# Values with tokens on the partitions, ki and key head 0 taken in x's order, the halo in plain float32, and a ring that grows from nine buffers to nineteen

### Which function is being tuned?

```python
h = _rmsnorm(x, norm1)                                  # x: 512 tokens x 2048, float32
proj = einsum('bsd,de->bse', h, w_in)                   # weights float32
u_pool, c_b, c_c, c_x, q, k, v, qi, ki, wi, gates = split(proj)
a = _multiscale_pool(u_pool, pool_w, pool_scale)        # trailing windows 2, 4, 8, 16: needs earlier tokens
b = _short_conv(c_b, c_c, c_x, conv_w)                  # z = c_c * c_x; 3 taps: needs z of 2 earlier tokens
q = _rmsnorm(q per head, q_gain); k = _rmsnorm(k per head, k_gain)
c = _sparse_attention(q, k, v, qi, ki, wi, topk=128)    # 8 heads of 128, keys and values of all tokens
merged = sigmoid(gates[0])*(a@w_pool_out) + sigmoid(gates[1])*(b@w_conv_out) + sigmoid(gates[2])*(c@w_attn_out)
x = x + merged @ w_o
f = square(relu(_rmsnorm(x, norm2) @ w_ff1))            # 2048 -> 8192
x = x + f @ w_ff2                                       # 8192 -> 2048
```

### What does the change do?

The stream is rewritten in finer slots: a unit of keys is taken in four quarters (512 columns of the buffer, split one at a time, four split parts in place of three of twice the size). ki and key head 0 are interleaved by quarters in the order in which x's four chunks land, ahead of everything else. Values are made in two groups of 512 columns (four heads each): for each of 16 feature tiles k, four blocks of 128 tokens of x's high and low parts are stationary and the 512 weight columns stream, into four banks, so that the values come out with tokens on the partitions and are not turned. Group 0 is taken with the idx and q columns, one slot each in turn; the other seven key heads and value group 1 are spread evenly over the halo, gate, pool and conv columns. The halo groups are column units in plain float32, with four more products of 32 tokens in the four quarters of the array for the tokens before. x is loaded into places of its own; the ring has nine buffers, gets two more after the last logits, and one more for each two feature tiles of value group 1 (eight in all). The bytes read stay the same: 253 units.

```diff
-    idx = steps(("idx", 0), KH)
-    units = idx[:2] + [("rows", "ki", 0)] + idx[2:4] + [("rows", "k", 0)] + idx[4:] + [("rows", "k", 1)]
-    fill = steps(("halo", 0), KH) + steps(("halo", 1), KH // 2) + steps(("q", 0), KH)
-    for name in (("gate", 0), ("gate", 1), ("pool", 0), ("gate", 2), ("pool", 1), ("gate", 3), ("conv", 0),
-                 ("gate", 4), ("conv", 1), ("gate", 5)):
-        fill += steps(name, KH if name[0] == "gate" else PW // P // 2)
-    heads = [("v", h) for h in range(4)] + [("k", h) for h in range(2, 8)] + [("v", h) for h in range(4, 8)]
-    for n, head in enumerate(heads):
-        units.extend(fill[:SHARES[n]])
-        fill = fill[SHARES[n]:]
-        units.append(("rows", *head))
-    units += fill
+    def row(kind, n):
+        return [("rows", kind, n, q) for q in range(QUARTERS)]
+
+    slots = [s for pair in zip(row("ki", 0), row("k", 0)) for s in pair]
+    values = [[("vals", g, k // QUARTERS, k % QUARTERS) for k in range(KT)] for g in range(GROUPS_V)]
+    light = steps(("idx", 0), KH) + steps(("q", 0), KH)
+    for heavy, unit in zip(values[0], light):
+        slots += [heavy, unit]
+    light = steps(("halo", 0), KH) + steps(("halo", 1), KH // 2)
+    for name in (("gate", 0), ("pool", 0), ("gate", 1), ("pool", 1), ("gate", 2), ("conv", 0),
+                 ("gate", 3), ("conv", 1), ("gate", 4), ("gate", 5)):
+        light += steps(name, KH if name[0] == "gate" else PW // P // 2)
+    heavy = [s for h in range(1, HEADS) for s in row("k", h)] + values[1]
+    done = 0
+    for n, h in enumerate(heavy):
+        until = -(-(n + 1) * len(light) // len(heavy))
+        slots += light[done:until] + [h]
+        done = until
     attn = [steps(("attn", h), KH // 2) for h in range(2)]
...
+    def row(kind, n):
+        return [("rows", kind, n, q) for q in range(QUARTERS)]
+
+    slots = [s for pair in zip(row("ki", 0), row("k", 0)) for s in pair]
+    values = [[("vals", g, k // QUARTERS, k % QUARTERS) for k in range(KT)] for g in range(GROUPS_V)]
+    light = steps(("idx", 0), KH) + steps(("q", 0), KH)
+    for heavy, unit in zip(values[0], light):
+        slots += [heavy, unit]
+    light = steps(("halo", 0), KH) + steps(("halo", 1), KH // 2)
+    for name in (("gate", 0), ("pool", 0), ("gate", 1), ("pool", 1), ("gate", 2), ("conv", 0),
+                 ("gate", 3), ("conv", 1), ("gate", 4), ("gate", 5)):
+        light += steps(name, KH if name[0] == "gate" else PW // P // 2)
+    heavy = [s for h in range(1, HEADS) for s in row("k", h)] + values[1]
+    done = 0
+    for n, h in enumerate(heavy):
+        until = -(-(n + 1) * len(light) // len(heavy))
+        slots += light[done:until] + [h]
+        done = until
     attn = [steps(("attn", h), KH // 2) for h in range(2)]
-    units += attn[0][:3] + attn[1][:3] + attn[0][3:] + attn[1][3:]
+    slots += attn[0][:2] + attn[1][:2] + attn[0][2:] + attn[1][2:]
...
-LOADS = [("unit", 0), ("x", 0), ("x", 1), ("unit", 1), ("x", 2), ("x", 3)] + [("unit", u) for u in range(2, NU)]
-RAWS, MORE_RAWS = 6, 8
...
+PARTS = 4
+LEAD = 6
...
+LOADS = [("unit", 0), ("x", 0), ("unit", 1), ("x", 1), ("x", 2), ("x", 3), ("own", 0), ("cst", 0)]
+LOADS += [("unit", u) for u in range(2, NU)]
+RAWS, KEY_RAWS, X_RAWS = 9, 2, KT // 2
+
+
+def ring():
+
+    free = [(-1.0, b, None) for b in range(RAWS)]
+    free += [(LOGITS_AT + 1.0, RAWS + b, ("keys", 0)) for b in range(KEY_RAWS)]
+    free += [(VALUE_AT[1, 2 * i + 1] + 0.0, RAWS + KEY_RAWS + i, ("values", 2 * i + 1)) for i in range(X_RAWS)]
+    count, out = {}, {}
+    for load in LOADS:
+        if load[0] != "unit":
+            continue
+        free.sort(key=lambda f: f[:2])
+        _, b, before = free.pop(0)
+        out[load] = (b, count.get(b, 0), before)
+        count[b] = count.get(b, 0) + 1
+        unit = UNITS[load[1]]
+        if unit[0] == "cols":
+            free.append((float(SLOTS.index(unit)), b, load))
+        else:
+            free.append((HEAVY[LAST_PIECE[unit]] - LEAD + 1.0, b, load))
+    return out
+
+
...
-            def halo_columns(name, i, s, piece):
-                for tokens, part in ((own_hi, w_hi), (own_hi, w_lo), (own_lo, w_hi)):
-                    for j in range(PIECE // S):
-                        k, bank = (2 * i + s, j) if name[1] == 0 else (4 * i + 2 * s + j, 0)
-                        mm = pe.matmul(banks[0:TH, ACC_OF[name][bank][0], :], tokens[:, k, :],
-                                       part[piece % PARTS][:, S * j:S * j + S],
-                                       start=k == 0 and tokens is own_hi and part is w_hi,
-                                       stop=k == KT - 1 and tokens is own_lo)
-                return mm
-
-            def columns(u, name, i, units):
+            def columns(unit):
+                _, name, i, units = unit
+                if i == 0:
+                    claim(name)
+                    if name[0] == "halo":
+                        claim(("early", name[1]))
+                await_unit(pe, unit)
+                acc, block_of = bank_of(name), raw_of(unit)
                 for s in range(2):
+                    if name == ("halo", 1):
+                        for half in range(2):
+                            pe.matmul(acc[T * half:T * half + T, :], stationary(name, 4 * i + 2 * s + half),
+                                      block_of[:, GC * s + S * half:GC * s + S * half + S],
+                                      start=i == 0 and s == 0, stop=i == units - 1 and s == 1)
+                        continue
                     k = 2 * i + s
-                    if k == 0:
-                        for b, n in ACC_OF[name]:
-                            if n:
-                                pe.wait_ge(acc_taken[b], n)
                     await_stationary(name, k)
-                    if name[0] == "halo":
-                        piece = 2 * SPLIT_AT[u] + s
-                        pe.wait_ge(lo_done, piece + 1)
-                        halo_columns(name, i, s, piece).then_inc(used, 1)
-                        continue
-                    if s == 0:
-                        await_load(pe, ("unit", u))
                     for half in range(2):
-                        mm = pe.matmul(acc_bank(name)[T * half:T * half + T, :], stationary(name, k),
-                                       raw_of(("unit", u))[:, s, S * half:S * half + S],
+                        mm = pe.matmul(acc[T * half:T * half + T, :], stationary(name, k),
+                                       block_of[:, GC * s + S * half:GC * s + S * half + S],
                                        start=k == 0, stop=k == 2 * units - 1)
-                    mm.then_inc(used, 1)
-
-            def rows(u, kind, n):
-                o = bank_for((kind, n))
-                for s in range(2):
-                    piece = 2 * SPLIT_AT[u] + s
-                    pe.wait_ge(lo_done, piece + 1)
-                    for j in range(KH):
-                        k = KH * s + j
-                        wh = w_hi[piece % PARTS][:, P * j:P * j + P]
-                        wl = w_lo[piece % PARTS][:, P * j:P * j + P]
-                        first, last = k == 0, k == KT - 1
-                        if kind == "ki":
-                            pe.wait_ge(all_lo_done, k + 1)
-                        pe.matmul(o, wh, all_hi[:, k, :], start=first, stop=False)
-                        pe.matmul(o, wh, all_lo[:, k, :], start=False, stop=False)
-                        mm = pe.matmul(o, wl, all_hi[:, k, :], start=False, stop=last)
-                    mm.then_inc(used, 1)
-
-            for name, i in PE_AFTER[-1]:
-                steps[name](i)
-            for u, unit in enumerate(UNITS):
-                if unit[0] == "cols":
-                    columns(u, *unit[1:])
+                if name[0] == "halo":
+                    for j in range(4):
+                        k = 2 * i + j // 2 if name[1] == 0 else 4 * i + j
+                        mm = pe.matmul(bank_of(("early", name[1]))[EARLY * j:EARLY * j + EARLY, :], own[:, k, 0:EARLY],
+                                       block_of[:, S * j:S * j + S], start=i == 0, stop=i == units - 1)
+                mm.then_inc(used, 1)
+
+            def row_quarter(slot):
+                n, (_, kind, h, q) = PIECE_AT[slot], SLOTS[slot]
+                o = claim((kind, h)) if q == 0 else bank_of((kind, h))
+                pe.wait_ge(lo_done, n + 1)
+                for j in range(4):
+                    k = 4 * q + j
+                    wh = w_hi[n % PARTS][:, P * j:P * j + P]
+                    wl = w_lo[n % PARTS][:, P * j:P * j + P]
+                    if kind == "ki":
+                        pe.wait_ge(all_lo_done, k + 1)
+                    pe.matmul(o, wh, all_hi[k][:], start=k == 0, stop=False)
+                    pe.matmul(o, wh, all_lo[k][:], start=False, stop=False)
+                    mm = pe.matmul(o, wl, all_hi[k][:], start=False, stop=k == KT - 1)
+                mm.then_inc(used, 1)
+
```

(260 more changed lines are left out.)

621 lines of the change are left out of this document (280 added, 341 removed).

### What did one profiled run look like?

The page is one execution under the profiler, slowest core; times in us unless marked ns, Lnnn a source line. Parts: engine busy times, 40 slices in busy tenths (PEclk is TensorE's granted clock), DMA queues, the critical chain, the costliest instruction groups (busy, mean ns, idle before and its releaser), DMA issues.

```text
span 912.1 us, 7123 instructions; the slowest of 8 cores (907.2 to 912.1 us)
## 1 busy us (share of the span) xinstructions
PE 695.2 (76%) x3056; PEld 318.1 (35%) x3056; DVE 178.9 (20%) x242; ACT 154.3 (17%) x205; POOL 12.8 (1%) x20
## 2 busy tenths in 40 slices
PE   3299888899999999999776666666666666666665
PEld 0166466465656555555221111111111211111111
DVE  2942458753131312231010000000000000000000
ACT  4602544222232323140000000000000000000000
POOL 0000000400000000000000000000000000000000
PEclk9599999999999999999999999999999999999999
DMA  8967546669898899888999999999999999999996
GB/s 274 304 207 235 183 158 231 205 221 300 280 301 297 286 298 300 283 281 272 334 344 346 329 344 345 346 331 340 346 341 330 343 345 346 331 343 347 339 336 235
DMA packets 37902, 272.59 MB, mean 299 GB/s; under 512 B 4208, under 2 KB 4336, under 8 KB 4976
## 3 DMA queue, kind: packets, MB, share of 16 engines
q1 hardware_dynamic: 37872, 272.15, 88.9%
HBM read 271.61 MB, written 0.52 MB: 298 GB/s over the span
## 4 chain that ended last, share of the span: by engine, by line
DMA 52%; PE 40%; DVE 5%; ACT 3%; issue 1%; SPq 0%; ACTq 0%; DVEq 0%
DMA raw<-w 51%; PE banks L687 13%; PE banks L704 7%; PE banks L705 7%; PE banks L706 7%; PE banks L665 2%; DVE w_lo L981 2%; DMA raw<-xT 1%; ACT all_hi L750 1%; DVE work L1053 1%; DVE st L1051 1%; ACT all_sq L755 1%; PE banks L572 1%; DVE all_sq L969 0%; ACT w_hi L764 0%
## 5 line engine op out<-in xcount | busy, mean ns | idle before, releaser
L687 PE MATMUL banks<-raw,f_st 128*64 128x512 f32 x512 | 125.3, 611 | 70.8 <-DMA raw<-w 70.8
L687 PE MATMUL banks<-raw,h2T 128*64 128x512 f32 x512 | 124.0, 604 | 71.7 <-DMA raw<-w 71.7
L704 PE MATMUL banks<-all_hi,w_hi 128*128 128x512 f32 x272 | 109.7, 403 | 21.9 <-DVE w_lo L981 21.9
L687 PE MATMUL banks<-raw,own 128*64 128x512 f32 x512 | 121.0, 612 | 4.0 <-DMA raw<-w 4.0
L705 PE MATMUL banks<-all_lo,w_hi 128*128 128x512 f32 x272 | 107.9, 397 | 0.0
L706 PE MATMUL banks<-all_hi,w_lo 128*128 128x512 f32 x272 | 107.4, 395 | 0.0
L981 DVE TENSOR_TENSOR w_lo<-raw,w_hi 128x1024 fp32r<-128x1024 f32 x58 | 70.6, 1247 | 108.2 <-ACT w_hi L764 107.9
L687 PEld LDWEIGHTS banks<-raw,f_st 128*64 128x64 f32 x512 | 32.8, 137 | 161.8 <-DMA raw<-w 90.9
L687 PEld LDWEIGHTS banks<-raw,h2T 128*64 128x64 f32 x512 | 32.4, 136 | 158.1 <-DMA raw<-w 86.6
L764 ACT ACTIVATE w_hi<-raw 128x1024 fp32r<-128x1024 f32 x58 | 59.4, 1052 | 68.3 <-PE banks L706 40.1
L704 PEld LDWEIGHTS banks<-all_hi,w_hi 128*128 128x128 f32 x272 | 52.0, 191 | 45.1 <-DVE w_lo L981 19.3
(11 more groups left out here) (177 smaller groups left out, 357.7 us busy)
## 6 DMA issues: line engine op xcount, KB each, us to landing
raw<-w SPq DMA_DIRECT2D x253, 1024.0 KB, 32.5
raw<-xT SPq DMA_DIRECT2D x4, 1024.0 KB, 16.6
cst<-cst SPq DMA_DIRECT2D x1, 849.0 KB, 22.9
h_own<-xoT SPq DMA_DIRECT2D x1, 640.0 KB, 6.7
x_res<-xres SPq DMA_DIRECT2D x1, 512.0 KB, 11.7
out<-y SPq DMA_DIRECT2D x2, 256.0 KB, 15.8
cst<-cst SPq DMA_DIRECT2D x1, 72.0 KB, 2.4
```

Of the source, the lines that this page charges most:

```text
L687: mm = pe.matmul(acc_bank(name)[T * half:T * half + T, :], stationary(name, k), raw_of(("unit", u))[:, s, S * half:S * half + S], start=k ...
L704: pe.matmul(o, wh, all_hi[:, k, :], start=first, stop=False)
```

### How fast was the old version?

| | before |
|---|---|
| measured time, median of 3 | 913.11 us |
| profiled execution, slowest of 8 cores | span 912.1 us (cores 907.2 to 912.1) |
| TensorE busy | 695.2 us (76%) |
| VectorE, ScalarE busy | 178.9 us, 154.3 us |
| DMA | 272.59 MB, mean 299 GB/s; weights in 253 transfers of 1024 KB |
| chain that ended last | DMA 52%, PE 40%, DVE 5%, ACT 3%, issue 1% |

### What happened to the run time?

New time over old: 0.9451, so faster.

862.9 us, median of 4 runs (862.56 to 863.44), at 0.9451 of the kernel before (95% interval 0.9436 to 0.9466): 5.5% faster. The forecast was 830 us with a range of 808 to 862, so the direction was right and about 33 us of the forecast gain are missing. The profiled execution has a span of 861.4 us (cores 855.8 to 861.4).

The account below looks back on a forecast made before the run. The prediction took TensorE to set the pace up to 439 us and DMA from there to the end: 800 us for the stream with start and end, plus 30 us of DMA time still lost, gave 830 us, range 808 to 862.

Parts of the forecast that it names:

- Who sets the pace: Whole kernel: TensorE limits up to 439 us, then DMA to the end; TensorE's saved time counts only through buffers freed earlier.
- the last value product: End of the values on TensorE: predicted near 400 us instead of 435.
- The start: First 46 us, TensorE busy only 12.5: heavy work was to run from about 12 us, worth 25 us.
- The DMA time still lost: While TensorE holds the ring back: some 30 us of DMA time still lost, against 112 us in the kernel before.
- the first value group: Stretch of value group 0: 14 of the 30 us of DMA time predicted as still lost.
- before the ring grows: Ahead of the added buffers: the rest of the 30 us lost, at about 3.5 us of TensorE a unit against 3.06.
- the stream itself: All 272 MB at 347 GB/s: about 792 us of DMA, 800 with start and end.
- TensorE's work: TensorE's products: predicted to hardly shrink, with values needing as many products as before.
- the turns of the value heads: Turning of values on TensorE: predicted to go, saving 5.1 us.
- The halo: Halo units in plain float32: predicted to save perhaps 5 us of TensorE.
- The finer slots: Heavy slots among light units: priced at 0.232 us a product, from 11.15 us for 48, with no passage cost.
- TensorE made to wait: At 68 heavy slots, 1.6 us each would eat the gain, ending about 930 us; chance of any slowdown over 2%: 0.03.

### Why was the prediction right in direction and 33 us short?

**The main cause.** The kernel reads the same 272 MB, at some 345 GB/s when nothing holds DMA. It lost 109 us of that DMA time up to 439 us and now loses 60; that is 49 of the 50 us gained (913.1 to 862.9 us). Two parts of the change make most of it. TensorE's products with split weights begin at 13.7 us instead of 41.5, because x and the weights are split in the order in which they land and the squares of x wait. And the ring has nine buffers in place of six and grows while the last values are made. With only the old preparation put back, the time rose from 0.9451 to 0.9650 of the kernel before (18.3 us); with only the old ring, to 0.9634 (16.9 us); with both, from 866.6 to 900.5 us on the same chip, 33.9 of the 50 us.

**Who sets the pace: right.** The prediction said that TensorE sets it first and DMA to the end, and that TensorE's saved time counts only through buffers freed earlier. When the start of the products was moved 23.7 us later, the last value product came 18.2 us and the end 18.3 us later. When 40 of the 48 32-token products of the halo were left out, TensorE was 7.8 us earlier and the end 8.3 us. The rate to the end was 341 GB/s in the kernels before and after alike, from 502 to 850 us. The Trainium skill (Perfetto Trace Analysis, "Engine Utilization") gives 358 GB/s as a core's share of HBM on trn2; by that, the trace's 341 to 347 GB/s are 95 to 97% of it, so the last stretch has little left to win.

**The start: right in kind, too large.** The prediction gave it 25 us. TensorE's idle time in the first 46 us fell from 33.5 to 17.4 us, by 16.1 us, and with the old preparation put back alone the kernel took 18.3 us more. Two things make that less than 25: with the old preparation in the new order the products begin at 37.4 us, not at 41.5, and the kernel after still has a gap of 3.7 us at 43 us (behind ScalarE), which that run does not have.

**The DMA time still lost: mis-sized, and the main miss.** The prediction added 30 us of lost DMA time to 800 us for the stream: 14 in the first value group and 16 "before the ring grows". From 46 to 114 us it was 12.6 us, near the forecast. From 114 to 342 us it was 39.4 us, not 16, and 2.2 more until 439 us: 54 us in place of 30, which is 24 of the 33 us missing. The prediction's own figures did not give 16 either: some 62 units pass in that stretch, and 3.5 us of TensorE against 3.06 of DMA loses 27 us on them. The other 12 us come nearly all from the price: 228 us for 62 units are 3.67 us a unit, not 3.5. By the rate of each stretch a unit took 4.19 us from 114 to 205 us (91 us at 250 GB/s are 21.7 units) and 3.39 us from 205 to 342. All the halo units, which are the dearest, lie in the first. There DMA cannot run further ahead than nine buffers, and what it loses it never gets back. Another 7 us are the stream itself: it was counted as 792 us, which is 344 GB/s, and from 502 to 850 us the rate was 341, at which 272.6 MB take 799 us.

**TensorE's work: it did not shrink.** The forecast took 35 us off TensorE's path: 25 for the start, 5.1 for the turns of the value heads, 5 for the halo. It put the last value product at 400 us "instead of 435", but in the kernel before that product came at 422.9 us, and eight column units followed it until 439.2 us. In the kernel after they all lie ahead of it, and it came at 408.8 us. For the same work TensorE's path became 30 us shorter, from 439.2 to 409.2 us, and all of that is waiting: its busy time up to there is 390.5 us before and 391.7 us after, its idle time 48.6 and 17.4 us. Of the 31 us less idle time 15 lie behind the first 46 us, where the prediction counted nothing.

**The halo: wrong sign.** It was to save 5 us. A halo unit before took 12 fp32r products of 0.232 us, 2.8 us; it now takes 1.87 us for the 64 tokens and 1.00 us more for four 32-token products, 2.87 us. Plain float32 removed the splitting of these units from ScalarE and VectorE, and nothing from TensorE's own work. In the kernel before, TensorE waited 6.7 us for the low parts of halo units (five waits, the longest 2.9 us), and that is gone; no run separates whether the plain halo or the finer splitting of the rest removed it.

**The finer slots: a term left out.** The prediction took 0.232 us for each product, read from 48 in a row (11.15 us). A slot of 12 takes 2.99 us, and a column unit behind one 1.87 us in place of 1.72. In the kernel after, between a column unit and the next (start us, us, engine, line, products):

```profile
358.78 1.94 PE L731 MATMUL banks<-raw,own 128*64 128x512 f32 x8
360.64 0.50 PE L764 MATMUL banks<-w_hi,all_hi 128*128 128x512 f32 x1
360.99 0.40 PE L765 MATMUL banks<-w_hi,all_lo 128*128 128x512 f32 x1
361.23 0.40 PE L766 MATMUL banks<-w_lo,all_hi 128*128 128x512 f32 x1
...
363.08 0.39 PE L765 MATMUL banks<-w_hi,all_lo 128*128 128x512 f32 x1
363.31 0.39 PE L766 MATMUL banks<-w_lo,all_hi 128*128 128x512 f32 x1
363.63 3.65 PE L731 MATMUL banks<-raw,own 128*64 128x512 f32 x16
```

The first product of the slot is followed after 0.35 us, the others after 0.23. The change has 59 such passages up to the last value product, the kernel before 15. With the slots in pairs it has 29, TensorE's busy time fell by 10.5 us (0.35 us a passage), that product came 7.8 us earlier, as TensorE waited 2.8 us more in that run, and the time fell by 6.1 us (to 0.9385 of the kernel before). So the 44 added passages cost some 15 us of TensorE (44 times 0.35, an estimate). By this estimate they took back what the change saved elsewhere: the 5.1 us of turns, and the products at the lower clock after the first wait (0.43 us each from 42.3 to 47.9 us in the kernel before, 0.23 after that). The Trainium skill (TensorEngine Tiling (Array Packing), "Key Properties") says that a change of the tiling mode drains TensorE; column units use 64 of 128 columns at a time and split products all 128, and the 0.35 us a passage would fit a small drain, though no run separates it from the change of type.

**TensorE made to wait: did not happen.** The prediction's strongest way to a slower kernel was that four small split parts and engines that work in order would make TensorE wait at each slot. In the kernel before, TensorE waited 28.6 us for VectorE's low parts up to 440 us (21.9 and 6.7 us), 17.6 of them at the start; after, it has no such wait beyond the first product. The absence of these waits, with the more even order, is the candidate for the remaining 16 us; with both the old preparation and the old ring put back the kernel still took only 0.9821 of the time before. From 114 to 205 us TensorE idled 10.1 us before (80.87 busy of 91) and 3.6 us in that kernel. The higher DMA rate of that kernel between 342 and 439 us (324 against 286 GB/s) may come of the even order, but no run separates the order from the form of the values or from the 5.1 us of turns.

### What carries over to other kernels?

Where a compute engine first holds a stream of loads back and DMA then runs to the end, the time is the DMA time of all bytes plus what was lost earlier; make that account stretch by stretch from the GB/s of the trace. An early microsecond of the pacing engine is worth its full price at the end, however far off, and room in the ring counts in the same way. Then check the forecast of the loss against its own figures: units in the stretch, times the pacing engine's price above DMA's. When large blocks of two kinds are cut into fine alternating slots, price the passage between them too.

### What was not expected of the hardware?

- A passage from a float32 column unit to a slot of fp32r products and back cost TensorE 0.35 us, worked out from 10.5 us of busy time for 30 passages; single rows show 2.99 us for 12 products against 11.15 for 48, and 1.87 us for a column unit behind such a slot against 1.72.
- Four 32-token products side by side took 1.00 us, more than half of the 1.87 us of a whole 64-token unit over the same columns.
- The full DMA rate differed between the chips, 336 against 341 GB/s from 502 to 850 us, and the kernel before took 921.2 us in the median on the slower one, where it took 911.96 and 913.11 us on the first.
